# All up chunks of the MLP with stationary activations, their squared results turned by TensorE

## The chip, the cores and the metric

The kernel runs on one core of a Trainium2 chip. The metric is the device time of one execution in microseconds (us), as the median of several runs. The profile is of one further execution. TensorE (PE in the profile) does the matmuls, and its weight loads have rows of their own (PEld); VectorE is DVE, ScalarE is ACT, GpSimd is POOL, SyncE is SP, which issues the loads.

## The reference

Two layers of a decoder trunk over 256 tokens of width 2048. Each layer is a token mixer (one input projection, three kinds of attention, one output projection), a layer norm, an MLP and a second layer norm. The MLP is the part that matters here:

```python
x = layer_norm(ALPHA * x + m, ln1_g[l], ln1_b[l])
hdn = jnp.square(jax.nn.relu(x @ w_up[l]))          # (256, 2048) @ (2048, 8192)
x = layer_norm(ALPHA * x + hdn @ w_down[l], ln2_g[l], ln2_b[l])
```

All of it is float32.

## The kernel before

**Chunks and units.** Every projection is cut into chunks of 512 weight columns over all 2048 rows, 102 chunks in all (51 for each layer). A chunk is 8 units of two 128-row tiles of weights. SP loads a chunk's raw weights in four transfers of 1 MB; each waits until VectorE has split the two units that lay in its place (`load`). ScalarE rounds a unit to a high part (`split_hi`, L768), VectorE subtracts to get a low part (`split_lo`, L1003), and TensorE multiplies high by high, high by low and low by high, which keeps nearly float32 accuracy. The split units lie in a ring of four (`RING`, tiles `w_hi` and `w_lo`): unit u of a chunk can be rounded only when TensorE is through with unit u - 4.

**Two kinds of chunk.** A *feature* chunk has the weights stationary (`feature_unit`, L477 and L481). For each of four groups of 128 columns and each 128-row tile it runs one matmul of 512 columns (the high and the low part of 256 tokens side by side) and one of 256. Results have features on the partitions and take four PSUM banks. ScalarE copies one half of each bank to SBUF (`copy_halves`, L775) and VectorE adds the other. A *token* chunk has the activations stationary (`token_tile`, L496 to L498): for each of two token tiles and each 128-row tile of weights three matmuls of 512 columns. Results have tokens on the partitions and take two banks.

**The MLP.** Its hidden width of 8192 is cut in four quarters. A quarter is 4 up chunks (`UPS`) and 4 down chunks (`N_OUT`), 32 up chunks in the two layers. The down chunks need the squared results with features on the partitions, in `act_b`, split in high and low. A feature chunk gives them so: VectorE adds the halves, squares (`take_hidden`, L1027, L1029), ScalarE rounds (L782), VectorE subtracts (L1034). Only the first up chunk of each layer (`MLP0`) is a token chunk before the change. For it `take_hidden_rows` (L1041, L1043) squares the rows of a token tile into `v_r`, `turn_hidden` (L533) turns them with four 128x128 transposes into the PSUM tile `pa`, and `turned_hidden_hi` (L786) and `turned_hidden_lo` (L1049) split them into `act_b`. `turn_x` (L525) does the same four transposes for the activations between the blocks; `take_x` (L793) and `take_x_lo` (L1064) split those.

**Order.** The order on each engine is written out by hand, unit by unit, and each engine runs its list strictly in that order; semaphores tie the lists together. After a block's layer norm `open_block` runs its first chunk one token tile after the other, with turns in between. In the MLP each engine does the leftovers of chunk c - 1 at given units of chunk c: VectorE took the hidden results at unit 1, and at chunk 1 of the MLP the rows at units 2 and 3.

Of the kernel before, what the change touches and what calls it, by code (L numbers as in the profile page):

```python
# [39 lines left out]
def build(nc, x, w_in, w_out, lam_vecs, a_norm_g, b_norm_g, c_norm_g, idx_k_norm_g, idx_k_norm_b,  # L40
# [57 lines left out]
    for layer in range(DEPTH):  # L98
        KIND += [k for k, _, _ in PROJ] + ["token"] * N_OUT
        WIDTH += [w for _, _, w in PROJ] + [COLS] * (NC - N_PROJ)  # L100
        for quarter in range(QUARTERS):
            KIND += ["token" if quarter == 0 and j == 0 else "feature" for j in range(UPS)] + ["token"] * N_OUT

    CLOSING = [c % NC in (LAST_OUT, LAST_DOWN) for c in range(ALL)]
    OPENING = [c > 0 and c % NC in (0, MLP0) for c in range(ALL)]
# [8 lines left out]
        if kind == "token":  # L114
            order = order[TT:] + order[:TT]
    FEATS = [sum(k == "feature" for k in KIND[:c]) for c in range(ALL)]
    UPS_BEFORE = [sum(KIND[d] == "feature" and d % NC >= MLP0 for d in range(c)) for c in range(ALL)]

    HID_L = QUARTERS * KT - (HC - TT)
    N_SOFT = (G - 1) * TT  # L120

    def x_count(e, t, j):
# [3 lines left out]
    def norm_count(n, t, j):  # L126
        return 2 * LOADS * n + LOADS * t + j + 1

    def hidden_count(layer, quarter, k):

        n = k + 1 if quarter > 0 else TT if k < HC else TT + k - HC + 1
        return layer * HID_L + (quarter * KT - (HC - TT) if quarter > 0 else 0) + n

    with ExitStack() as ctx:
        def sb(name, shape, dt=F32):
# [62 lines left out]
        lam_in = work[:, 4096:4096 + 4 * HD]  # L198
        lam_pairs = lam_in.rearrange("p (m two d) -> p m two d", two=2, d=HD)
        lam_products = work[:, 3072:3072 + 2 * HD].rearrange("p (m d) -> p m d", d=HD)  # L200
        hidden = k_t
        hidden_rows = v_r
        vec = work[:, 0:3072].rearrange("p (h j) -> p h j", h=N_BIAS)

# [15 lines left out]
        mix_ready = sem("mix_ready")  # L220
        rows_relu = sem("rows_relu")
        ht_ps = sem("ht_ps")
        hid_ready = sem("hid_ready")
        b_hi = sem("b_hi")
        b_ready = sem("b_ready")
        y_scaled = sem("y_scaled")
# [232 lines left out]
        def _(pe):  # L459
# [66 lines left out]
                                               y[:, t, (HC * j + i) * P:(HC * j + i + 1) * P], ident[:])  # L526
                last.then_inc(xt_ps, 1)

            def turn_hidden(layer, t):

                pe.wait_ge(rows_relu, TT * layer + t + 1)
                for i in range(HC):
                    last = nc.tensor.transpose(pa[:, t, i * P:(i + 1) * P], hidden_rows[:, t, i * P:(i + 1) * P], ident[:])  # L533
                last.then_inc(ht_ps, 1)
# [115 lines left out]
            def open_block(c, e):  # L650

                for t in range(TT):
                    for u in range(UNITS):
                        if t == 0:
                            pe.wait_ge(lo_ready, c * UNITS + u + 1)
                        if u % 2 == 0:
                            pe.wait_ge(a_ready, x_count(e, t, u // 2))
                        token_tile(c, u, t, act_a)
                        if t == 0:
                            if u == 0:  # L660
                                turn_x(e, 0, LOADS - 1)
                            if u >= UNITS - 2:
                                turn_x(e, 1, u - (UNITS - 2))
                        elif u < 2:
                            turn_x(e, 1, 2 + u)
                        if c % NC == MLP0 and (t, u) == (1, 5):
                            turn_hidden(c // NC, 0)

            def mixer(layer):
                for lc in range(MLP0):  # L670
# [43 lines left out]
            def mlp(layer):  # L714
                for quarter in range(QUARTERS):
                    for j in range(Q_CHUNKS):
                        c = layer * NC + MLP0 + quarter * Q_CHUNKS + j
                        if OPENING[c]:
                            open_block(c, 2 * layer + 1)
                            continue  # L720
                        if CLOSING[c]:
                            close_block(c, 2 * layer + 2)
                            continue
                        for u in range(UNITS):
                            if j < UPS:
                                feature_unit(c, u)
                                if (quarter, j, u) == (0, 1, 1):
                                    turn_hidden(layer, 1)
                                continue
                            if j == UPS:  # L730

                                pe.wait_ge(b_ready, hidden_count(layer, quarter, PAIR * u + 1))
                            token_unit(c, u, act_b)

            def warm(n):
                for _ in range(n):
# [14 lines left out]
        def _(act):  # L751
# [22 lines left out]
                    act.wait_ge(bank_full[b], USES[c][b] + 1)  # L774
                    nc.scalar.activation(half[:, n, :], pw[:, b, SEQ:2 * SEQ], ACT.Copy).then_inc(half_copied, 1)  # L775

            def hidden_hi(c):

                k0 = HC * ((c % NC - MLP0) % Q_CHUNKS)
                for n in range(HC):  # L780
                    act.wait_ge(hid_ready, HC * UPS_BEFORE[c] + n + 1)
                    nc.scalar.activation(act_b[:, k0 + n, 0, :], hidden[:, n, :], ACT.Copy).then_inc(b_hi, 1)  # L782

            def turned_hidden_hi(layer, t):
                act.wait_ge(ht_ps, TT * layer + t + 1)
                nc.scalar.activation(act_b[:, 0:HC, 0, t * P:(t + 1) * P], pa[:, t, :].rearrange("p (i t) -> p i t", i=HC),  # L786
                                     ACT.Copy).then_inc(b_hi, 1)

            def take_x(e, t, j):
# [173 lines left out]
            def mlp(layer):  # L963
                for j in range(QUARTERS * Q_CHUNKS):
                    c = layer * NC + MLP0 + j
                    if OPENING[c]:
                        open_block(c, 2 * layer)
                        continue
                    if CLOSING[c]:
                        close_block(c, 2 * layer + 1)  # L970
                        continue
                    for u in range(UNITS):
                        split_hi(c, u)
                        if j == 1 and u < 2:
                            take_x(2 * layer + 1, 1, 2 + u)
                        if (j, u) == (1, 3):
                            turned_hidden_hi(layer, 0)
                        if (j, u) == (1, 5):
                            turned_hidden_hi(layer, 1)
                        if u == AHEAD - 1 and KIND[c - 1] == "feature":  # L980
                            copy_halves(c - 1)
                            hidden_hi(c - 1)

            for layer in range(DEPTH):
                mixer(layer)
# [8 lines left out]
        def _(dve):  # L994
# [23 lines left out]
                full(c, b)  # L1018
                V.tensor_copy(v_r[:, t, :], pw[:, b, :]).then_inc(bank_free[b], 1)

            def take_hidden(c):

                k0 = HC * ((c % NC - MLP0) % Q_CHUNKS)
                layer, quarter = c // NC, (c % NC - MLP0) // Q_CHUNKS
                for n, b in enumerate(BANKS[c]):
                    dve.wait_ge(half_copied, HC * FEATS[c] + n + 1)
                    V.tensor_tensor(hidden[:, n, :], pw[:, b, 0:SEQ], half[:, n, :], ALU.add).then_inc(bank_free[b], 1)  # L1027
                    dve.wait_ge(bank_free[b], USES[c][b] + 1)
                    V.scalar_tensor_tensor(out=hidden[:, n, :], in0=hidden[:, n, :], scalar=0.0, in1=hidden[:, n, :],  # L1029
                                           op0=ALU.max, op1=ALU.mult).then_inc(hid_ready, 1)  # L1030
                for n in range(HC):
                    k = k0 + n
                    dve.wait_ge(b_hi, hidden_count(layer, quarter, k))
                    V.tensor_tensor(act_b[:, k, 1, :], hidden[:, n, :], act_b[:, k, 0, :].bitcast(F32), ALU.subtract) \  # L1034
                        .then_inc(b_ready, 1)

            def take_hidden_rows(c, t):

                b = BANKS[c][t]
# [4 lines left out]
                dve.wait_ge(bank_free[b], USES[c][b] + 1)  # L1044
                dve.sem_inc(rows_relu, 1)

            def turned_hidden_lo(layer, t):
                dve.wait_ge(b_hi, HID_L * layer + t + 1)
                V.tensor_tensor(act_b[:, 0:HC, 1, t * P:(t + 1) * P], pa[:, t, :].rearrange("p (i t) -> p i t", i=HC),  # L1049
                                act_b[:, 0:HC, 0, t * P:(t + 1) * P].bitcast(F32), ALU.subtract).then_inc(b_ready, 1)  # L1050

            def add_to_y(c, n, t, with_stats):
                b = BANKS[c][t]
# [348 lines left out]
            def mlp(layer):  # L1402
                for j in range(QUARTERS * Q_CHUNKS):
# [6 lines left out]
                        continue  # L1410
                    for u in range(UNITS):
                        split_lo(c, u)
                        if j == 1:
                            if u < 2:
                                take_x_lo(2 * layer + 1, 1, 2 + u)
                            if u == 2:
                                take_hidden_rows(c - 1, 0)
                            if u == 3:
                                take_hidden_rows(c - 1, 1)
                                turned_hidden_lo(layer, 0)  # L1420
                            if u == 5:
                                turned_hidden_lo(layer, 1)
                        elif u == AHEAD - 1 and KIND[c - 1] == "feature":
                            take_hidden(c - 1)
                        elif u == AHEAD - 1:
                            n = j % Q_CHUNKS - 1 - UPS if j % Q_CHUNKS else N_OUT - 1
                            if j == UPS + 1:
                                dve.wait_ge(y_scaled, TT * (2 * layer + 2))
                            for t in range(TT):
                                add_to_y(c - 1, n, t, j > (QUARTERS - 1) * Q_CHUNKS + UPS)  # L1430
# [44 lines left out]
```

## Time and profile before

| what | us |
|---|---|
| median of 3 runs | 2463.78 |
| lowest and highest run | 2461.43, 2467.45 |
| the profiled execution, its own time | 2460.8 |
| its span, first to last instruction | 2458.9 |
| TensorE busy | 2430.1 |
| VectorE busy | 1495.2 |
| ScalarE busy | 1113.8 |
| mean granted TensorE clock | 0.998 |

Busy time counts the instructions that the profiler shows for an engine. Matmuls are pipelined, so the sum of their durations is larger than the time that they take together; how fast TensorE goes is read from the distance between their starts.

### The profile page before, as it was taken

Reading aid. Unit: us, or ns where it says so; the run is one execution under the profiler, and the core shown is the slowest. Engines: PE = TensorE matmul, PEld = TensorE weight load, DVE = VectorE, ACT = ScalarE, POOL = GpSimd, SP = SyncE. Lnnn points to the kernel's source line nnn. Section 1 sums busy time; section 2 is a strip of 40 time slices with the busy share of each in tenths; the row PEclk is TensorE's granted clock in tenths of the full one; section 3 lists DMA queues with packets and bytes.
Section 4 is the critical chain, followed back from the end, with each engine's and each line's share of the span. In section 5 each row is a group of like instructions: output and inputs, shape, how many; then the busy total and the mean of one; then the engine's idle time right before and its main releaser. Section 6 shows DMA issues by size and latency. Waiting matters only on the chain.

```text
span 2458.9 us, 30025 instructions
## 1 busy us (share of the span) xinstructions
PE 2430.1 (99%) x12620; PEld 2066.5 (84%) x12620; DVE 1495.2 (61%) x1966; ACT 1113.8 (45%) x1489; POOL 86.3 (4%) x94
## 2 busy tenths in 40 slices
PE   9999999999999999999999999999999999999997
PEld 8888888878888888888878888888788888888886
DVE  5576666676556556556665766665765555655566
ACT  4445444444345344344444444543453443443443
POOL 3000000030000000000110000000300000000001
PEclk9999999999999999999999999999999999999999
DMA  9545555655665555655555545546555565555553
GB/s 304 171 164 179 170 169 169 229 176 184 214 197 189 189 188 192 199 190 187 175 170 174 172 163 168 169 169 239 171 189 193 184 201 193 188 189 191 193 195 107
DMA packets 229654, 457.94 MB, mean 186 GB/s; under 512 B 7408, under 2 KB 12272, under 8 KB 228368
## 3 DMA queue, kind: packets, MB, share of 16 engines
q1 hardware_dynamic: 227904, 444.89, 54.7%
q0 software_dynamic: 1616, 11.14, 1.2%
q8 instruction: 99, 1.62, 0.3%
q14 instruction: 35, 0.29, 0.0%
HBM read 452.33 MB, written 3.67 MB: 185 GB/s over the span
## 4 chain that ended last, share of the span: by engine, by line
PE 93%; DVE 4%; ACT 2%; issue 0%; DMA 0%; ACTq 0%; DVEq 0%
PE pw L477 33%; PE pw L481 16%; PE pw L496 14%; PE pw L498 14%; PE pw L497 14%; DVE w_lo L1003 1%; PE pa L553 1%; DVE y L1095 1%; PE pa L629 1%; ACT y L876 1%; PE pa L550 1%; DVE act_a L1064 0%; ACT w_hi L768 0%; PE pa L637 0%; DVE act_b L1003 0%
## 5 line engine op out<-in xcount | busy, mean ns | idle before, releaser
L1003 DVE TENSOR_TENSOR w_lo<-raw,w_hi 128x1024 fp32r<-128x1024 f32 (+1 forms) x820 | 987.5, 1221 | 679.8 <-ACT w_hi L768 671.9
L768 ACT ACTIVATE w_hi<-raw 128x1024 fp32r<-128x1024 f32 (+1 forms) x820 | 847.5, 1046 | 996.0 <-PE pw L498 522.0
L477 PE MATMUL pw<-act_a,w_hi 128*128 128x512 f32 x3456 | 1089.2, 396 | 0.0
L481 PEld LDWEIGHTS pw<-act_a,w_lo 128*128 128x128 f32 x3456 | 649.2, 188 | 153.2
L481 PE MATMUL pw<-act_a,w_lo 128*128 128x256 f32 x3456 | 679.1, 278 | 0.0
L477 PEld LDWEIGHTS pw<-act_a,w_hi 128*128 128x128 f32 x3456 | 528.1, 189 | 1.7
L496 PE MATMUL pw<-w_hi,act_b 128*128 128x512 f32 x1216 | 474.3, 390 | 0.1
L498 PE MATMUL pw<-w_hi,act_b 128*128 128x512 f32 x1216 | 473.2, 389 | 0.0
L497 PE MATMUL pw<-w_lo,act_b 128*128 128x512 f32 x1216 | 473.1, 389 | 0.0
L498 PEld LDWEIGHTS pw<-w_hi,act_b 128*128 128x128 f32 x1216 | 228.2, 188 | 47.7
L496 PEld LDWEIGHTS pw<-w_hi,act_b 128*128 128x128 f32 x1216 | 228.2, 188 | 47.5 <-DVE act_b L1253 0.9
L497 PEld LDWEIGHTS pw<-w_lo,act_b 128*128 128x128 f32 x1216 | 228.3, 188 | 46.8
L775 ACT ACTIVATE half<-pw 128x256 f32<-128x256 f32 x216 | 83.0, 384 | 180.2 <-PE pw L481 180.2
L496 PE MATMUL pw<-w_hi,act_a 128*128 128x512 f32 (+1 forms) x336 | 128.0, 381 | 6.8 <-DVE w_lo L1003 5.3
L498 PE MATMUL pw<-w_hi,act_a 128*128 128x512 f32 (+1 forms) x336 | 123.8, 368 | 0.0
L497 PE MATMUL pw<-w_lo,act_a 128*128 128x512 f32 (+1 forms) x336 | 123.7, 368 | 0.0
L1056 DVE TENSOR_TENSOR y<-y,pw 128x512 f32<-128x512 f32 x80 | 55.0, 687 | 105.5 <-PE pw L498 105.5
L433 POOL TENSOR_TENSOR y<-y,work 128x512 f32<-128x512 f32 x30 | 49.4, 1668 | 1529.4 <-DVE y L1095 1529.4
L496 PEld LDWEIGHTS pw<-w_hi,act_a 128*128 128x128 f32 x336 | 63.3, 189 | 21.2 <-DVE w_lo L1003 4.9
L1027 DVE TENSOR_TENSOR k_t<-pw,half 128x256 f32<-128x256 f32 x120 | 50.4, 420 | 47.5 <-ACT half L775 47.5
L498 PEld LDWEIGHTS pw<-w_hi,act_a 128*128 128x128 f32 x336 | 63.3, 188 | 11.0
L497 PEld LDWEIGHTS pw<-w_lo,act_a 128*128 128x128 f32 x336 | 63.4, 189 | 9.8 <-issue 0.5
(151 smaller groups left out, 1101.5 us busy)
## 6 DMA issues: line engine op xcount, KB each, us to landing
raw<-in_w_up_dram SPq DMA_DIRECT2D x128, 1024.0 KB, 5.3
raw<-in_w_down_dram SPq DMA_DIRECT2D x128, 1024.0 KB, 5.1
raw<-in_w_in_dram SPq DMA_DIRECT2D x124, 1024.0 KB, 5.0
raw<-in_w_out_dram SPq DMA_DIRECT2D x32, 1024.0 KB, 5.1
raw<-in_w_in_dram SPq DMA_DIRECT2D x8, 512.0 KB, 10.7
work<-in_ln_g_dram POOLq DMA_DIRECT2D x4, 1024.0 KB, 4.9
work<-in_ln_b_dram POOLq DMA_DIRECT2D x4, 1024.0 KB, 7.5
raw<-in_w_in_dram SPq DMA_DIRECT2D x8, 288.0 KB, 3.2
```

The source lines that it names most:

```text
L433: nc.gpsimd.tensor_tensor(y[:, t, cols], y[:, t, cols], ln_b[:, cols], ALU.add).then_inc(done, 1)
L477: nc.tensor.matmul(pw[:, b, :], hi[:, i, cols], act_a[:, k].rearrange("p a t -> p (a t)"), start=(k == 0), stop=False)
L481: last = nc.tensor.matmul(pw[:, b, SEQ:2 * SEQ], lo[:, i, cols], act_a[:, k, 0, :], start=False, stop=(k == KT - 1))
L496: nc.tensor.matmul(pw[:, b, 0:width], x_hi, hi[:, i, :], start=(k == 0), stop=False)
L497: nc.tensor.matmul(pw[:, b, 0:width], x_hi, lo[:, i, :], start=False, stop=False)
L498: last = nc.tensor.matmul(pw[:, b, 0:width], x_lo, hi[:, i, :], start=False, stop=(k == KT - 1))
L550: last = nc.tensor.matmul(pa[:, 0, h * P:(h + 1) * P], q_t[:, h, 0:P], keys(h)[:, 0:P], start=True, stop=True)
L768: nc.scalar.activation(unit_hi(c, u), raw[:, PAIR * u:PAIR * (u + 1), 0:WIDTH[c]], ACT.Copy) \
L775: nc.scalar.activation(half[:, n, :], pw[:, b, SEQ:2 * SEQ], ACT.Copy).then_inc(half_copied, 1)
L1003: V.tensor_tensor(unit_lo(c, u), raw[:, PAIR * u:PAIR * (u + 1), 0:WIDTH[c]], unit_hi(c, u).bitcast(F32), ALU.subtract).then_inc(lo_ready, 1)
L1027: V.tensor_tensor(hidden[:, n, :], pw[:, b, 0:SEQ], half[:, n, :], ALU.add).then_inc(bank_free[b], 1)
L1056: V.tensor_tensor(piece, piece, pw[:, b, :], ALU.add).then_inc(bank_free[b], 1)
```

## The change

All 32 up chunks become token chunks. `take_hidden`, `hidden_hi`, `hidden_count` and their semaphore go; `take_hidden_rows`, `turn_hidden`, `turned_hidden_hi` and `turned_hidden_lo` serve every up chunk. The leftovers of up chunk c - 1 lie in chunk c (the next up chunk, or the first down chunk): VectorE takes the rows after its splits of units 0 and 1, TensorE turns the two token tiles after units 2 and 3, ScalarE rounds them behind its `split_hi` of units 3 and 4, and VectorE subtracts behind its `split_lo` of units 4 and 5. The turn of the first up chunk's rows that stood in `open_block` goes to the same place.

```diff
-            KIND += ["token" if quarter == 0 and j == 0 else "feature" for j in range(UPS)] + ["token"] * N_OUT
+            KIND += ["token"] * Q_CHUNKS
...
-            def turn_hidden(layer, t):
-
-                pe.wait_ge(rows_relu, TT * layer + t + 1)
+            def turn_hidden(c, t):
+
+                n = TT * ups_before(c) + t
+                pe.wait_ge(rows_relu, n + 1)
+                if n >= TT:
+
+                    pe.wait_ge(b_ready, n + 1 - TT)
                 for i in range(HC):
                     last = nc.tensor.transpose(pa[:, t, i * P:(i + 1) * P], hidden_rows[:, t, i * P:(i + 1) * P], ident[:])
                 last.then_inc(ht_ps, 1)
...
-                        if c % NC == MLP0 and (t, u) == (1, 5):
-                            turn_hidden(c // NC, 0)
...
-                            if j < UPS:
-                                feature_unit(c, u)
-                                if (quarter, j, u) == (0, 1, 1):
-                                    turn_hidden(layer, 1)
-                                continue
-                            if j == UPS:
-
-                                pe.wait_ge(b_ready, hidden_count(layer, quarter, PAIR * u + 1))
-                            token_unit(c, u, act_b)
+                            if j == UPS and u % 2 == 0:
+
+                                pe.wait_ge(b_ready, TT * (ups_before(c - UPS) + u // 2 + 1))
+                            token_unit(c, u, act_a if j < UPS else act_b)
+                            if 1 <= j <= UPS and 2 <= u < 2 + TT:
+                                turn_hidden(c - 1, u - 2)
...
-            def hidden_hi(c):
-
+            def turned_hidden_hi(c, t):
+                act.wait_ge(ht_ps, TT * ups_before(c) + t + 1)
                 k0 = HC * ((c % NC - MLP0) % Q_CHUNKS)
...
-                        if (j, u) == (1, 3):
-                            turned_hidden_hi(layer, 0)
-                        if (j, u) == (1, 5):
-                            turned_hidden_hi(layer, 1)
-                        if u == AHEAD - 1 and KIND[c - 1] == "feature":
-                            copy_halves(c - 1)
-                            hidden_hi(c - 1)
+                        if 1 <= j % Q_CHUNKS <= UPS and 3 <= u < 3 + TT:
+                            turned_hidden_hi(c - 1, u - 3)
...
-                        if j == 1:
-                            if u < 2:
-                                take_x_lo(2 * layer + 1, 1, 2 + u)
-                            if u == 2:
-                                take_hidden_rows(c - 1, 0)
-                            if u == 3:
-                                take_hidden_rows(c - 1, 1)
-                                turned_hidden_lo(layer, 0)
-                            if u == 5:
-                                turned_hidden_lo(layer, 1)
-                        elif u == AHEAD - 1 and KIND[c - 1] == "feature":
-                            take_hidden(c - 1)
+                        if j == 1 and u < 2:
+                            take_x_lo(2 * layer + 1, 1, 2 + u)
+                        if 1 <= j % Q_CHUNKS <= UPS:
+                            if u < TT:
+                                take_hidden_rows(c - 1, u)
+                            if 4 <= u < 4 + TT:
+                                turned_hidden_lo(c - 1, u - 4)
                         elif u == AHEAD - 1:
```

## Rows read from the trace of the kernel before

**Rows 1.** The page: busy time of TensorE, and its granted clock in 40 slices

```profile
PE 2430.1 (99%) x12620; PEld 2066.5 (84%) x12620; DVE 1495.2 (61%) x1966; ACT 1113.8 (45%) x1489; POOL 86.3 (4%) x94
...
PEclk9999999999999999999999999999999999999999
```

**Rows 2.** The page: the chain of work that ended last, by engine

```profile
PE 93%; DVE 4%; ACT 2%; issue 0%; DMA 0%; ACTq 0%; DVEq 0%
```

**Rows 3.** Timeline of ACT: start, duration; two feature chunks, then two down chunks

```profile
573.98 1.06 ACT L768 ACTIVATE w_hi<-raw 128x1024 fp32r<-128x1024 f32 x1 [1.78 <-PE pw L481]
...
596.27 1.06 ACT L768 ACTIVATE w_hi<-raw 128x1024 fp32r<-128x1024 f32 x1 [1.78 <-PE pw L481]
...
618.39 1.06 ACT L768 ACTIVATE w_hi<-raw 128x1024 fp32r<-128x1024 f32 x1 [1.72 <-PE pw L498]
...
640.15 1.06 ACT L768 ACTIVATE w_hi<-raw 128x1024 fp32r<-128x1024 f32 x1 [1.72 <-PE pw L498]
```

**Rows 4.** Timeline of PE: a turn in a stream of token matmuls

```profile
1752.24 0.39 PE L498 MATMUL pw<-w_hi,act_a 128*128 128x512 f32 x1
1752.47 0.60 PE L525 MATMUL pa<-ident,y 128*128 128x128 f32 x4
1752.82 0.48 PE L496 MATMUL pw<-w_hi,act_a 128*128 128x512 f32 x1
...
1755.66 0.39 PE L496 MATMUL pw<-act_b,act_a 128*128 128x512 f32 x1
...
1758.15 0.39 PE L498 MATMUL pw<-act_b,act_a 128*128 128x512 f32 x1
```

**Rows 5.** The instructions of L533, the turns of hidden rows

```profile
L533 PE MATMUL pa<-ident,v_r x16: 272/273/328, 539.4 to 1768.4; 128*128 128x128 f32 x16
```

**Rows 6.** Timeline of PE: the turn inside the opening chunk of the first MLP

```profile
538.19 0.39 PE L498 MATMUL pw<-act_b,act_a 128*128 128x512 f32 x1
...
539.36 0.66 PE L533 MATMUL pa<-ident,v_r 128*128 128x128 f32 x4 [0.79 <-DVEq L1045]
...
540.09 0.39 PE L497 MATMUL pw<-act_b,act_a 128*128 128x512 f32 x1
```

**Rows 7.** Timeline of PE, then of ACT: a turn and what ScalarE does behind it

```profile
507.11 0.60 PE L525 MATMUL pa<-ident,y 128*128 128x128 f32 x4
...
507.75 0.60 ACT L793 ACTIVATE act_a<-pa 128x512 fp32r<-128x512 f32 x1 [0.68 <-PE pa L525]
508.24 2.02 ACT L768 ACTIVATE w_hi<-raw 128x1024 fp32r<-128x1024 f32 x2
```

**Rows 8.** Timeline of DVE: the low split of the unit that ACT rounded at 618.39

```profile
619.48 1.23 DVE L1003 TENSOR_TENSOR w_lo<-raw,w_hi 128x1024 fp32r<-128x1024 f32 x1 [1.55 <-ACT w_hi L768]
```

**Rows 9.** Timeline of DVE, then of PE: TensorE starts again after a wait for VectorE

```profile
1748.39 0.68 DVE L1064 TENSOR_TENSOR act_a<-pa,act_a 128x512 fp32r<-128x512 f32 x1
...
1749.13 0.50 PE L496 MATMUL pw<-w_hi,act_a 128*128 128x512 f32 x1 [0.49 <-DVE act_a L1064]
1749.47 0.40 PE L497 MATMUL pw<-w_lo,act_a 128*128 128x512 f32 x1
```

**Rows 10.** Timeline of DVE: rows squared, the next split, and two adds around a chunk's end

```profile
1757.81 0.68 DVE L1041 TENSOR_SCALAR v_r<-pw 128x512 f32<-128x512 f32 x1
...
1759.35 1.23 DVE L1003 TENSOR_TENSOR w_lo<-raw,w_hi 128x1024 fp32r<-128x1024 f32 x1
...
630.64 0.69 DVE L1056 TENSOR_TENSOR y<-y,pw 128x512 f32<-128x512 f32 x1 [1.84 <-PE pw L498]
631.93 0.69 DVE L1056 TENSOR_TENSOR y<-y,pw 128x512 f32<-128x512 f32 x1 [0.59 <-PE pw L498]
```

**Rows 11.** Groups by line: the work of VectorE and ScalarE on feature results

```profile
L775 ACT ACTIVATE half<-pw 128x256 f32<-128x256 f32 x216 | 83.0, 384 | 180.2 <-PE pw L481 180.2
...
L1027 DVE TENSOR_TENSOR k_t<-pw,half 128x256 f32<-128x256 f32 x120 | 50.4, 420 | 47.5 <-ACT half L775 47.5
```

**Rows 12.** Windows: busy us (x instructions) PE, PEld, DVE, ACT, POOL; clock, DMA share, GB/s

```profile
500.00:512.00 12.00, 12.00 (x61) 9.95 (x60) 10.24 (x15) 8.53 (x13) 7.34 (x4) 1.00 0.02 6
```

More of the change, by code:

```diff
@@ L116, in build @@
     FEATS = [sum(k == "feature" for k in KIND[:c]) for c in range(ALL)]
-    UPS_BEFORE = [sum(KIND[d] == "feature" and d % NC >= MLP0 for d in range(c)) for c in range(ALL)]
-    HID_L = QUARTERS * KT - (HC - TT)
     N_SOFT = (G - 1) * TT
@@ L127, in norm_count, with ups_before @@
         return 2 * LOADS * n + LOADS * t + j + 1
-    def hidden_count(layer, quarter, k):
-        n = k + 1 if quarter > 0 else TT if k < HC else TT + k - HC + 1
-        return layer * HID_L + (quarter * KT - (HC - TT) if quarter > 0 else 0) + n
+    def ups_before(c):
+        layer, m = c // NC, c % NC - MLP0
+        return layer * QUARTERS * UPS + m // Q_CHUNKS * UPS + m % Q_CHUNKS
     with ExitStack() as ctx:
@@ L200, in build @@
         lam_products = work[:, 3072:3072 + 2 * HD].rearrange("p (m d) -> p m d", d=HD)
-        hidden = k_t
         hidden_rows = v_r
@@ L222, in build @@
         ht_ps = sem("ht_ps")
-        hid_ready = sem("hid_ready")
         b_hi = sem("b_hi")
@@ L775, in copy_halves @@
                     nc.scalar.activation(half[:, n, :], pw[:, b, SEQ:2 * SEQ], ACT.Copy).then_inc(half_copied, 1)
-            def hidden_hi(c):
+            def turned_hidden_hi(c, t):
+                act.wait_ge(ht_ps, TT * ups_before(c) + t + 1)
                 k0 = HC * ((c % NC - MLP0) % Q_CHUNKS)
[L780 to L786, printed above, removed]
+                nc.scalar.activation(act_b[:, k0:k0 + HC, 0, t * P:(t + 1) * P], pa[:, t, :].rearrange("p (i t) -> p i t", i=HC),
                                      ACT.Copy).then_inc(b_hi, 1)
@@ L1019, in take_values @@
                 V.tensor_copy(v_r[:, t, :], pw[:, b, :]).then_inc(bank_free[b], 1)
[L1021 to L1035, printed above, removed]
             def take_hidden_rows(c, t):
@@ L1045, in take_hidden_rows, with turned_hidden_lo @@
                 dve.sem_inc(rows_relu, 1)
[L1047 to L1050, printed above, removed]
+            def turned_hidden_lo(c, t):
+                dve.wait_ge(b_hi, TT * ups_before(c) + t + 1)
+                k0 = HC * ((c % NC - MLP0) % Q_CHUNKS)
+                V.tensor_tensor(act_b[:, k0:k0 + HC, 1, t * P:(t + 1) * P], pa[:, t, :].rearrange("p (i t) -> p i t", i=HC),
+                                act_b[:, k0:k0 + HC, 0, t * P:(t + 1) * P].bitcast(F32), ALU.subtract).then_inc(b_ready, 1)
             def add_to_y(c, n, t, with_stats):
```

## Prediction

> **What bounds the kernel now.** I read the page first: TensorE is busy for 2430.1 us of the span, VectorE 61% and ScalarE 45%, and the granted clock is at full speed, the 2.4 GHz level, in all 40 slices [rows 1]. Then the chain of work that ended last: 93% of it is TensorE [rows 2]. So what counts is how long TensorE takes for its stream and how often that stream stops. Work taken from VectorE or ScalarE is worth nothing by itself, and work given to them costs only where TensorE ends up waiting for it. Busy time cannot tell the two kinds of chunk apart, so I then read their pace in the timeline.
>
> **Pace of the two kinds of chunk.** ScalarE may round a unit only when TensorE has left the ring's place, so its roundings tick with TensorE. Over two feature chunks the same unit comes at 573.98 and 596.27: 22.29 us a chunk. Over two down chunks, which are token chunks, at 618.39 and 640.15: 21.76 us, or 2.72 us a unit [rows 3]. Both kinds stream the same columns (64 x (512 + 256) = 96 x 512 = 49,152); the feature chunk does it in 128 matmuls, the token chunk in 96. A moved chunk therefore gains 0.53 us. 30 of the 32 up chunks move: **-15.9 us**. An up chunk reads `act_a` where the down chunk reads `act_b`. Rows 4 shows both sources in one stream, with no difference that would change a term.
>
> **What a turn costs.** Four transposes in a stream of token matmuls: the L498 before starts at 1752.24, the turn at 1752.47, the 24th matmul behind it at 1758.15 [rows 4]. From L498 to L498 that is 5.91 us, and 24 matmuls at 21.76/96 = 0.2267 us take 5.44. The turn costs 0.47 us, though the four last 0.27 us each when taken singly [rows 5]: they overlap. Nothing covers this; TensorE is the bound, and the turns stand in its order. 60 turns are new (two for each of 30 chunks): **+28.2 us**. Bounds: 0.35 us, if only the distance from the turn to the next matmul counted [rows 4]; 1.1 us, if the four went one after the other at their full 0.27. I take 0.47, because it is measured in the surroundings that the new turns will have.
>
> That last bound has an advocate. The Trainium skill (TensorE: Matmul & The Clock Gate, Part 4: PE-mode transpose) gives about 275 ns for a 128x128 transpose in a kernel's context, and says that transposes don't count as activity for the clock gate. By 275 ns each, the 60 turns would cost 66 us instead of 28. The trace has that duration but not that distance between starts, and the distance is what adds up.
>
> **The four old turns.** In each opening chunk the first turn stops TensorE: L498 starts at 538.19, the second matmul behind the turn at 540.09, 1.90 us where two steps of 0.2267 would be 0.45 [rows 6]. It waits there for VectorE's rows, with nothing else queued ahead of it. In the new place the rows are long ready, so its 1.45 us become 0.47; for two layers **-2.0 us**. The second turn of each layer already stands in the stream, inside a feature chunk, and stays at its price. What is late next after the removed stall: the low part of the opening's last activations, which VectorE now writes behind one pair of row operations. By the durations of 0.68 and of 1.54 us from the first row operation to the next split [rows 10] it is ready more than 1 us before its unit. I cost this at nothing; if the cover failed it would be below 1 us, twice.
>
> **What ScalarE's new wait holds up.** This is the term that the change does not name. In a host chunk (the one after an up chunk; 32 of them) ScalarE waits for turn 0 behind unit 2 and for turn 1 behind unit 3. Queued behind those two waits on ScalarE are the roundings of units 4 and 5, behind them VectorE's splits of 4 and 5, and for these TensorE waits. Before, unit 4 could be rounded as soon as unit 0 was done, 8 us ahead. Put turn 0 at time 0:
>
> - From a turn's start to the copy: 507.11 to 507.75, 0.64. From the copy's start to the rounding's: 0.49 [rows 7]. The rounding takes 1.06 [rows 3]; VectorE starts 0.03 behind it (618.39 + 1.06, then 619.48) and takes 1.23 [rows 8]. TensorE starts 0.06 after VectorE is done (1748.39 + 0.68, then 1749.13) [rows 9]. Sum: 3.51 us from a turn to a unit that TensorE can use.
> - A turn and the unit of 12 matmuls behind it take 3.19 us (1752.47 to 1755.66), and the first matmul comes 0.35 after the turn starts [rows 4].
> - Unit 4: wanted at 3.19 + 0.35 = 3.54, ready at 3.51. It fits, by 0.03 us.
> - Unit 5: wanted at 3.19 + 3.19 = 6.38. Its rounding is behind turn 1, so it is ready at 3.19 + 3.51 = 6.70. TensorE stands 0.32 us, and the first step after such a stop is 0.34 instead of 0.23 [rows 9], 0.11 more.
>
> That is 0.43 us in each host chunk, 32 times: **+13.8 us**. Units 6 and 7 have no wait ahead of them and are about 1 us early. Bounds: nothing, if the chain were 0.32 us shorter than these rows say; 0.54, if unit 4 were also late by a trifle and paid its own 0.11 (its delay postpones unit 5, so the two waits don't add).
>
> The other new wait is harmless. VectorE waits for the first result bank before its split of unit 1. The first tile is free about 1.06 us before the chunk ends and the second 0.23 after (630.64 and 631.93 around 631.70) [rows 10]. Row operations and split take 1.54 + 1.23, so unit 1 is there at about 1.7 where 2.72 wants it, and unit 2 at about 4.4 where 5.44 does. With 1 us of cover gone, each would cost up to that lateness per host chunk. The loads behind these splits start some us later than before, with over 10 us to spare: a load of 1 MB waits for a split and is wanted most of a chunk later.
>
> **What leaves VectorE and ScalarE.** For each moved chunk, four half copies of 0.38 us, four adds of 0.42 [rows 11] and three more such groups go; four row operations of 0.68, two copies of 0.60 and two subtractions of 0.68 come [rows 7, 9, 10]. Both engines have less to do. They were not on the path, so this is nothing.
>
> **Sum:** -15.9 + 28.2 - 2.0 + 13.8 = +24.1 us on the profiled execution's 2460.8, so 2484.9. That execution lies 3.0 us under the median of the runs, 2463.8, so I predict **2488 us**, 1.0% slower.
>
> **Rivals.**
>
> 1. *No wait at units 4 and 5.* The terms are then -15.9 + 28.2 - 2.0 = +10.3: 2474 us. For it: unit 5 is late by 0.32 us only, one tenth of the chain's 3.51 us. Against it: each link is a row that hardly varies, and a shorter link has to be found. Chance 0.07.
> 2. *More is late than I see.* Say unit 4 is late by 0.3 us as well and the delay reaches unit 6 or the rows: up to 0.3 us more per host chunk, 10 us, 2498 us. For it: the margin of unit 4 is 0.03 us. Against it: a wait at 4 shortens the one at 5. Chance 0.06.
> 3. *The faster side: a turn is nearly free in its new place*, because its loads and transposes slip under the 512-column matmuls. The sum turns negative by more than 0.3% (7.4 us), if a turn costs under 0.17 us and nobody waits: -15.9 - 2.0 + 60 x 0.17 = -7.7. At 0.1 us it would be 2452 us. Against it: 0.35 us from a turn to the next matmul, eight or more times in the trace, always in the stream. Chance 0.02.
> 4. *Transposes at full length.* 1.1 us a turn: 60 x 0.63 = 38 us more, 2526 us, less the part of the wait that the longer turn hides. Chance 0.02.
> 5. *The clock falls to 1.2 GHz after turns.* In the closing stretch with four turns within 6 us the clock stays at 1.00 [rows 12], and the new turns are two in a chunk of 23 us. If each cost one unit at twice the distance, it would be 60 x 2.7 = 160 us. Chance 0.01. That the change does nothing is not possible, since the program order is fixed.
>
> **How the numbers follow.** The forecast has 0.82, with a range of its own of 2483 to 2494 (the wait per host between 0.32 and 0.54, a turn between 0.44 and 0.49, and the 3 us between profile and median). With part of rivals 1 and 2 the range is 2477 to 2497. 0.3% is about what a measurement of this kernel can tell from no change. Slower by more than that: forecast, rivals 1, 2, 4 and 5, less the chance that rival 1 comes with a smaller turn: 0.94. Within 0.3%: 0.04. Faster: 0.02.
>
> **What the profile after would show.** The distance between roundings in the up chunks should be 21.76 us where there are no turns (first up chunk of a quarter) and 23.1 in a host chunk. `turn_hidden` should have 256 transposes of 0.27 us, no long wait ahead of them, and 0.35 us from each turn to its next matmul. The waits should have a new entry: TensorE's L496 released by VectorE's L1003, 32 times or a little less, about 0.3 us each and about 10 us in all; ScalarE should be waiting for the turns. I am wrong if that entry is missing (rival 1), if it is several times larger (rival 2), or if the matmuls behind a turn follow faster or slower than here.

## The result, and the profile after

The changed kernel takes 2488.05 us (median; 2485.52 to 2488.43), the kernel before 2462.61 beside it: ratio 1.0101, 95% interval 1.0089 to 1.0113. It is 25.4 us, or 1.0%, slower. The profiled execution has a span of 2486.5 us.

The page of the changed kernel, answering to [rows 1] and [rows 2]: busy time by engine, the granted clock, and the chain by engine.

```profile
PE 2453.8 (99%) x11900; PEld 2045.7 (82%) x11900; DVE 1468.1 (59%) x1786; ACT 1055.7 (42%) x1309; POOL 85.8 (3%) x94
...
PEclk9999999999999999999999999999999999999999
...
PE 90%; DVE 5%; ACT 3%; issue 1%; DMA 0%; SPq 0%; ACTq 0%; DVEq 0%
```

VectorE and ScalarE are busy for less time than before, and the kernel is slower. TensorE runs 720 instructions fewer and is busy 24 us longer. The chain says where to look: VectorE and ScalarE together rise from 6% to 8% of it, so TensorE now waits for them somewhere.

The timeline of ScalarE in two host chunks (a host chunk is one in which an up chunk's results are turned), answering to [rows 3] and [rows 7]:

```profile
576.20 0.60 ACT L773 ACTIVATE act_b<-pa 128x512 fp32r<-128x512 f32 x1 [7.54 <-PE pa L531]
576.70 1.05 ACT L761 ACTIVATE w_hi<-raw 128x1024 fp32r<-128x1024 f32 x1
579.41 0.60 ACT L773 ACTIVATE act_b<-pa 128x512 fp32r<-128x512 f32 x1 [1.67 <-PE pa L531]
579.91 3.89 ACT L761 ACTIVATE w_hi<-raw 128x1024 fp32r<-128x1024 f32 x4
...
599.37 0.60 ACT L773 ACTIVATE act_b<-pa 128x512 fp32r<-128x512 f32 x1 [7.54 <-PE pa L531]
```

ScalarE stands idle for 7.54 us ahead of its first copy, then 1.67 ahead of the second, and only behind each copy comes a rounding (L761) of weights that had lain ready all the time. The four merged roundings after the second copy are units 5 to 7 and the next chunk's unit 0, made up in a hurry. From copy to copy (576.20 to 599.37) a host chunk takes 23.17 us; in the second layer it is 23.13 (1808.70 to 1831.83). The forecast was 21.76 + 2 x 0.47 + 0.43 = 23.13.

The timeline of VectorE, then of TensorE, in the same host chunk, answering to [rows 4], [rows 8] and [rows 9]:

```profile
580.99 1.23 DVE L985 TENSOR_TENSOR w_lo<-raw,w_hi 128x1024 fp32r<-128x1024 f32 x1 [1.39 <-ACT w_hi L761]
...
575.57 0.60 PE L531 MATMUL pa<-ident,v_r 128*128 128x128 f32 x4
575.92 0.48 PE L490 MATMUL pw<-w_hi,act_a 128*128 128x512 f32 x1
...
578.78 0.60 PE L531 MATMUL pa<-ident,v_r 128*128 128x128 f32 x4
579.13 0.48 PE L490 MATMUL pw<-w_hi,act_a 128*128 128x512 f32 x1
...
581.73 0.39 PE L492 MATMUL pw<-w_hi,act_a 128*128 128x512 f32 x1
582.27 0.50 PE L490 MATMUL pw<-w_hi,act_a 128*128 128x512 f32 x1 [0.15 <-DVE w_lo L985]
582.61 0.39 PE L491 MATMUL pw<-w_lo,act_a 128*128 128x512 f32 x1
```

From the second turn (578.78) to unit 5 (582.27) are 3.49 us; the forecast's chain of six links had 3.51. Unit 4 did not wait: 12 matmuls lie between the turns and the stream goes on. Unit 5 came 0.54 us after the matmul before it instead of 0.23, and its second step was 0.34. All 32 host chunks have such a gap at unit 5: about 0.54 in the first layer, 0.51 (last host of a quarter 0.47) in the second. The profile shows as idle time 0.15 us of it in twelve host chunks and nothing in the other twenty, because the modelled ends of pipelined matmuls cover the rest. The distance between starts shows it all. The same place in the second layer, in the timeline of TensorE:

```profile
1811.24 0.60 PE L531 MATMUL pa<-ident,v_r 128*128 128x128 f32 x4
...
1814.23 0.39 PE L492 MATMUL pw<-w_hi,act_a 128*128 128x512 f32 x1
1814.74 0.50 PE L490 MATMUL pw<-w_hi,act_a 128*128 128x512 f32 x1
```

From the turn to unit 5 are 3.50 us, as in the first layer. The stop is 0.03 to 0.04 us shorter because the twelve matmuls ahead of it take that much longer (the last starts 2.99 us after the turn, and 2.95 in the first layer).

The instructions of the turns, answering to [rows 5]:

```profile
L531 PE MATMUL pa<-ident,v_r x256: 270/272/273, 552.4 to 2396.5; 128*128 128x128 f32 x128
```

256 transposes, none with idle time ahead of it: the stop of [rows 6] is gone too. The first part of the kernel, which the change does not touch, ran 3.1 us longer in this execution than in the profiled one of before: the first turn of the first closing chunk (the last chunk of the first mixer) starts at 507.11 there [rows 7] and at 510.20 here.

```profile
510.20 0.60 PE L519 MATMUL pa<-ident,y 128*128 128x128 f32 x4
```

Of the 27.6 us between the spans, 24.5 lie behind that point; the forecast was 24.1. The stretch behind that point compares executions more closely than the whole time. The part ahead of it took between 507.1 and 511.6 us in the eleven profiled executions of this document, with the same work in all of them, while the stretch from the first turn of the first MLP's last chunk to that of the second mixer's last chunk, which is the same work in all too, took 504.1 to 504.2 us in each (1222.93 to 1727.04 before, 1238.57 to 1742.73 here).

### The profile page after: what moved, and what is told of

Same layout as the page of the kernel before. It is cut to its first block, busy times and chain, and to the rows that moved or that the text cites. A ratio compares the mean times of both kernels' runs of the same rounds, so it can differ in the third digit from the quotient of the medians.

```text
span 2486.5 us, 28315 instructions
## 1 busy us (share of the span) xinstructions
PE 2453.8 (99%) x11900; PEld 2045.7 (82%) x11900; DVE 1468.1 (59%) x1786; ACT 1055.7 (42%) x1309; POOL 85.8 (3%) x94
## 4 chain that ended last, share of the span: by engine, by line
PE 90%; DVE 5%; ACT 3%; issue 1%; DMA 0%; SPq 0%; ACTq 0%; DVEq 0%
PE pw L490 21%; PE pw L492 21%; PE pw L491 21%; PE pw L471 14%; PE pw L475 7%; DVE w_lo L985 3%; ACT w_hi L761 2%; PE pa L531 1%; PE pa L551 1%; DVE y L1062 1%; PE pa L627 1%; ACT y L863 1%; PE pa L548 1%; DMA raw<-in_w_in_dram 0%; DVE act_a L1031 0%
## 5 line engine op out<-in xcount | busy, mean ns | idle before, releaser
L761 ACT ACTIVATE w_hi<-raw 128x1024 fp32r<-128x1024 f32 (+1 forms) x820 | 843.3, 1045 | 894.1 <-PE pw L492 672.6
L490 PE MATMUL pw<-w_hi,act_a 128*128 128x512 f32 (+1 forms) x1296 | 509.2, 393 | 10.0 <-DVE w_lo L985 7.1
L492 PE MATMUL pw<-w_hi,act_a 128*128 128x512 f32 (+1 forms) x1296 | 498.2, 384 | 0.0
L491 PE MATMUL pw<-w_lo,act_a 128*128 128x512 f32 (+1 forms) x1296 | 497.4, 384 | 0.0
L471 PE MATMUL pw<-act_a,w_hi 128*128 128x512 f32 x1536 | 487.4, 399 | 1.6 <-DVE w_lo L985 1.6
L490 PE MATMUL pw<-w_hi,act_b 128*128 128x512 f32 x1216 | 476.7, 392 | 1.0
L475 PEld LDWEIGHTS pw<-act_a,w_lo 128*128 128x128 f32 x1536 | 289.3, 188 | 68.3
L475 PE MATMUL pw<-act_a,w_lo 128*128 128x256 f32 x1536 | 302.7, 278 | 0.0
L490 PEld LDWEIGHTS pw<-w_hi,act_a 128*128 128x128 f32 x1296 | 243.6, 188 | 69.6 <-DVE w_lo L985 18.3
L492 PEld LDWEIGHTS pw<-w_hi,act_a 128*128 128x128 f32 x1296 | 243.5, 188 | 49.7
L491 PEld LDWEIGHTS pw<-w_lo,act_a 128*128 128x128 f32 x1296 | 243.9, 188 | 45.3 <-issue 0.5
L490 PEld LDWEIGHTS pw<-w_hi,act_b 128*128 128x128 f32 x1216 | 228.2, 188 | 51.4 <-DVE w_lo L985 4.3
L471 PEld LDWEIGHTS pw<-act_a,w_hi 128*128 128x128 f32 x1536 | 235.9, 189 | 2.8 <-DVE w_lo L985 1.7
L773 ACT ACTIVATE act_b<-pa 128x512 fp32r<-128x512 f32 x64 | 38.4, 599 | 305.0 <-PE pa L531 305.0
L1007 DVE TENSOR_SCALAR v_r<-pw 128x512 f32<-128x512 f32 x64 | 44.0, 687 | 111.5 <-PE pw L492 111.5
```

Source lines behind the costliest of these rows:

```text
L471: nc.tensor.matmul(pw[:, b, :], hi[:, i, cols], act_a[:, k].rearrange("p a t -> p (a t)"), start=(k == 0), stop=False)
L475: last = nc.tensor.matmul(pw[:, b, SEQ:2 * SEQ], lo[:, i, cols], act_a[:, k, 0, :], start=False, stop=(k == KT - 1))
L490: nc.tensor.matmul(pw[:, b, 0:width], x_hi, hi[:, i, :], start=(k == 0), stop=False)
L491: nc.tensor.matmul(pw[:, b, 0:width], x_hi, lo[:, i, :], start=False, stop=False)
L492: last = nc.tensor.matmul(pw[:, b, 0:width], x_lo, hi[:, i, :], start=False, stop=(k == KT - 1))
L761: nc.scalar.activation(unit_hi(c, u), raw[:, PAIR * u:PAIR * (u + 1), 0:WIDTH[c]], ACT.Copy) \
```

## The experiments

**Is it ScalarE's list?** Three orders of the same work on ScalarE, all else as in the changed kernel. e1 puts both copies two units later:

```diff
-                        if 1 <= j % Q_CHUNKS <= UPS and 3 <= u < 3 + TT:
-                            turned_hidden_hi(c - 1, u - 3)
+                        if 1 <= j % Q_CHUNKS <= UPS and 5 <= u < 5 + TT:
+                            turned_hidden_hi(c - 1, u - 5)
```

> The changed kernel, but ScalarE copies the turned results behind its roundings of units 5 and 6 instead of 3 and 4; the turns stay where they are. My theory (the wait of unit 5 behind ScalarE's second copy is worth 0.43 us in each of 32 host chunks): 2488.0 - 13.8 = 2474 us, 0.56% under the changed kernel, and no wait of L490 for L985 is left in the host chunks. Rival (the turns alone make the whole difference, at about 0.68 us each, and the wait lies in time that is lost anyway): 2488 us, unchanged.

Measured: 2472.95 us (2471.68 to 2476.81), ratio to before 1.0047, 1.003 to 1.0063. That is 15.1 us under the changed kernel, or 14.0 when each is taken against the kernel before measured beside it (11.4 us over it here, 25.4 there). TensorE goes straight through unit 5; the timeline of TensorE in e1 at the second turn, and at the start of unit 5 (580.90 to 581.35):

```profile
577.95 0.60 PE L531 MATMUL pa<-ident,v_r 128*128 128x128 f32 x4
...
580.90 0.39 PE L492 MATMUL pw<-w_hi,act_a 128*128 128x512 f32 x1
581.12 0.39 PE L490 MATMUL pw<-w_hi,act_a 128*128 128x512 f32 x1
581.35 0.39 PE L491 MATMUL pw<-w_lo,act_a 128*128 128x512 f32 x1
```

e2 moves the second copy alone. e3 moves the first copy alone, to right ahead of the second, so that the rounding of unit 4 no longer stands behind it. The first two added lines are e2, those behind the dots e3:

```diff
-                        if 1 <= j % Q_CHUNKS <= UPS and 3 <= u < 3 + TT:
-                            turned_hidden_hi(c - 1, u - 3)
+                        if 1 <= j % Q_CHUNKS <= UPS and u in (3, 5):
+                            turned_hidden_hi(c - 1, u // 2 - 1)
...
+                        if 1 <= j % Q_CHUNKS <= UPS and u == 4:
+                            for t in range(TT):
+                                turned_hidden_hi(c - 1, t)
```

> The changed kernel, but only the second copy is moved, from behind the rounding of unit 4 to behind that of unit 5. My theory (unit 4 fits by 0.03 us behind copy 0, only unit 5 is late): 2474 us, the same as with both copies moved. Rival (unit 4 is late as well and part of the price is its own): between 2474 and 2488, by what the first copy still costs; at 0.11 us for each host 2478.

> The changed kernel, but both copies stand behind the rounding of unit 4, so that unit 4 is early and unit 5 is still behind copy 1. My theory: unchanged, 2488 us, since unit 5 alone is late. Rival (unit 4 carries the price): 2474 us.

Measured: e2 2472.83 us (ratio 1.0044, 1.0029 to 1.0059), e3 2485.91 us (ratio 1.0101, 1.0086 to 1.0116). Moving the second copy is worth as much as moving both; moving the first alone is worth nothing that the interval would show, and behind the first turn of the first closing chunk the profiles of e3 and of the changed kernel agree to 0.1 us (1976.4 and 1976.3). So the whole price is at unit 5, and the 0.03 us by which the forecast had unit 4 fit were enough.

**The same wait, removed from the other side.** e9 leaves ScalarE and VectorE alone and turns one unit earlier:

```diff
-                            if 1 <= j <= UPS and 2 <= u < 2 + TT:
-                                turn_hidden(c - 1, u - 2)
+                            if 1 <= j <= UPS and 1 <= u < 1 + TT:
+                                turn_hidden(c - 1, u - 1)
```

> The changed kernel, but TensorE turns the two tiles after units 1 and 2 instead of 2 and 3; ScalarE's and VectorE's lists are untouched, and every turn is still done. My theory (what counts is the distance from a turn to the unit behind its copy, now one unit longer): no wait, 2474 us like the kernels with late copies. Rival (the removed wait in those came from some other effect of the order on ScalarE): 2488 us.

Measured: 2472.21 us (2471.12 to 2472.48), ratio 1.0037, 1.0024 to 1.005. No host chunk has a gap at unit 5. Either end of the distance will do; what counts is how far a turn is ahead of the unit whose rounding waits behind its copy.

**Doses.** e8 gives ScalarE one copy more ahead of copy 1:

```diff
+                if t == 1:
+                    nc.scalar.activation(half[:, 0:2, :].rearrange("p i t -> p (i t)"), pa[:, t, :], ACT.Copy)
                 nc.scalar.activation(act_b[:, k0:k0 + HC, 0, t * P:(t + 1) * P], pa[:, t, :].rearrange("p (i t) -> p i t", i=HC),
                                      ACT.Copy).then_inc(b_hi, 1)
```

> The changed kernel with one ScalarE copy more in each host chunk (turned results of tile 1 into an unused tile), right ahead of copy 1 and so ahead of the rounding of unit 5; a copy behind a copy takes 0.49 us from start to start. My theory (unit 5 is late by 0.3 us, and ScalarE's list sets it): 0.49 us more of waiting in each of 32 host chunks, 15.7 us, 2488.0 + 15.7 = 2504 us. Rival (ScalarE has slack there, as its busy share of 42% suggests): 2488 us.

Measured: 2503.86 us (2501.97 to 2507.9), ratio 1.0169, 1.0152 to 1.0186: 15.8 us over the changed kernel. ScalarE is busy for two fifths of the span, and yet 0.49 us more of its work at this place comes out in full, 32 times. Timelines of ScalarE, then of TensorE, in e8:

```profile
578.46 0.60 ACT L774 ACTIVATE half<-pa 128x512 f32<-128x512 f32 x1 [1.67 <-PE pa L531]
578.95 0.59 ACT L775 ACTIVATE act_b<-pa 128x512 fp32r<-128x512 f32 x1
579.43 3.90 ACT L761 ACTIVATE w_hi<-raw 128x1024 fp32r<-128x1024 f32 x4
...
580.77 0.39 PE L492 MATMUL pw<-w_hi,act_a 128*128 128x512 f32 x1
581.80 0.50 PE L490 MATMUL pw<-w_hi,act_a 128*128 128x512 f32 x1 [0.64 <-DVE w_lo L987]
```

The gap at unit 5 is now 1.03 us, 0.49 more than 0.54.

e4 turns one unit later instead (units 3 and 4, ScalarE's list as it was):

```diff
-                            if 1 <= j <= UPS and 2 <= u < 2 + TT:
-                                turn_hidden(c - 1, u - 2)
+                            if 1 <= j <= UPS and 3 <= u < 3 + TT:
+                                turn_hidden(c - 1, u - 3)
```

> The changed kernel, but TensorE turns the two tiles after units 3 and 4 instead of 2 and 3, and ScalarE's list is left as it is. My theory: unit 4 is wanted 0.35 us after the turn starts and ready after 3.51, unit 5 the same behind turn 1, so each waits 3.16 us and pays 0.11 to start again: 32 x 6.5 = 209 us in place of 13.8, about 2683 us. Rival (the roundings are not bound to the turns): 2488 us.

Measured: 2741.17 us (2740.74 to 2741.6), ratio 1.1134. The wait is where it was forecast and as long, but the time is 58 us above it. The timeline of TensorE at a turn and the unit behind it, and two windows, the second over the two waits (busy us (x instructions) of PE, PEld, DVE, ACT, POOL; clock, DMA share, GB/s):

```profile
555.24 0.60 PE L531 MATMUL pa<-ident,v_r 128*128 128x128 f32 x4
558.72 0.79 PE L490 MATMUL pw<-w_hi,act_a 128*128 128x512 f32 x1 [2.89 <-DVE w_lo L985]
559.32 0.63 PE L491 MATMUL pw<-w_lo,act_a 128*128 128x512 f32 x1
559.74 0.63 PE L492 MATMUL pw<-w_hi,act_a 128*128 128x512 f32 x1
...
540.00:555.00 15.00, 15.00 (x67) 12.40 (x67) 4.11 (x5) 0.17 (x1) 0.00 (x0) 1.00 0.75 273
555.00:565.00 10.00, 7.09 (x22) 5.17 (x20) 1.83 (x2) 1.54 (x2) 0.00 (x0) 0.66 0.00 0
```

From turn to unit are 3.48 us. After the stop the matmuls follow every 0.42 us instead of 0.23: the granted clock fell to its lower level, 1.2 GHz, and its mean in that window is 0.66. Between neighbouring token matmuls the whole timeline has 287 steps of 0.35 to 0.45 us here and 12 in the changed kernel. 275 x (0.425 - 0.227) = 54 us, nearly all of the 58. The clock did not fall every time: in 5 of the 32 host chunks, each the first of its quarter, the same two stops left it at full. One of them (turns at 767.55 and 773.94, units at 771.04 and 777.43):

```profile
767.00:777.00 10.00, 4.64 (x24) 3.41 (x22) 2.68 (x3) 3.97 (x6) 0.00 (x0) 1.00 0.00 1
777.00:787.00 10.00, 9.57 (x42) 7.95 (x43) 6.63 (x8) 5.14 (x6) 0.00 (x0) 1.00 0.63 211
```

Why it stayed there is open. The theory of the wait holds; its price as I had it for this run left the clock out.

**What a turn costs.** e5 is e1 with the four transposes of each turn done twice:

```diff
-                for i in range(HC):
+                for i in range(2 * HC):
+                    i = i % HC
                     last = nc.tensor.transpose(pa[:, t, i * P:(i + 1) * P], hidden_rows[:, t, i * P:(i + 1) * P], ident[:])
```

> Both copies late as in the first experiment (2474 us expected for it), and each turn's four transposes are done twice, into the same place. My theory (the price is that of the transposes themselves, some 0.11 us each in a row): 64 more turns x 0.44 = 28 us, 2502 us. Rival (most of the 0.47 us is a fixed price for going from long matmuls to transposes and back): below 64 x 0.15 = 10 us more, 2484 us or less. Transposes one after the other at their full 0.27 us would give 2543 us.

Measured: 2499.31 us (2498.84 to 2499.68), ratio 1.015, 1.0135 to 1.0166: 26.4 us over e1, or 0.41 us for four transposes. In its timeline eight take 0.79 us to the next matmul, where four took 0.35:

```profile
574.29 1.03 PE L532 MATMUL pa<-ident,v_r 128*128 128x128 f32 x8
575.08 0.48 PE L490 MATMUL pw<-w_hi,act_a 128*128 128x512 f32 x1
```

So nearly all of a turn's 0.47 us is the transposes', about 0.11 each, and little of it is a fixed price.

**What the kind of chunk gives.** e6 is e1 without any turn of hidden rows. It leaves the turn out, so its down chunks multiply unturned rows, a different product of the same size:

```diff
                             token_unit(c, u, act_a if j < UPS else act_b)
-                            if 1 <= j <= UPS and 2 <= u < 2 + TT:
-                                turn_hidden(c - 1, u - 2)
...
-                act.wait_ge(ht_ps, TT * ups_before(c) + t + 1)
+                act.wait_ge(rows_relu, TT * ups_before(c) + t + 1)
...
-                nc.scalar.activation(act_b[:, k0:k0 + HC, 0, t * P:(t + 1) * P], pa[:, t, :].rearrange("p (i t) -> p i t", i=HC),
+                nc.scalar.activation(act_b[:, k0:k0 + HC, 0, t * P:(t + 1) * P], hidden_rows[:, t, :].rearrange("p (i t) -> p i t", i=HC),
...
-                V.tensor_tensor(act_b[:, k0:k0 + HC, 1, t * P:(t + 1) * P], pa[:, t, :].rearrange("p (i t) -> p i t", i=HC),
+                V.tensor_tensor(act_b[:, k0:k0 + HC, 1, t * P:(t + 1) * P], hidden_rows[:, t, :].rearrange("p (i t) -> p i t", i=HC),
```

> Both copies late, and the turns are left out: ScalarE and VectorE split the squared rows as they stand, unturned, so the down chunks multiply another matrix of the same size. What is left of the change is the kind of the chunks. My theory: before, less 15.9 us for 30 token chunks in place of feature chunks, less 3.8 us for the four old turns and the stop at two of them (2 x 1.45 + 2 x 0.44): 2462.6 - 19.7 = 2443 us. Rival (token chunks on the activations of the up projection are no faster than feature chunks): 2459 us.

Measured: 2441.88 us (2440.81 to 2443.86), ratio 0.9918, 0.9905 to 0.9932: 20.2 us under before. The token chunks are worth what their pace says: in e6 ScalarE's roundings come every 21.76 us from chunk to chunk, in the up chunks as in the down chunks. e1 less e6 gives the 64 turns: 31.1 us, or 31.6 when each is taken against the kernel before measured beside it, 0.49 us each.

**The old stop alone.** e7 is the kernel before with the first turn of each MLP moved out of the opening chunk, to behind unit 0 of the next:

```diff
-                        if c % NC == MLP0 and (t, u) == (1, 5):
-                            turn_hidden(c // NC, 0)
...
-                                if (quarter, j, u) == (0, 1, 1):
-                                    turn_hidden(layer, 1)
+                                if (quarter, j) == (0, 1) and u < TT:
+                                    turn_hidden(layer, u)
```

> The kernel before, with one edit: the turn in the opening chunk of each MLP moves into the next chunk, behind its unit 0. My theory: the stop of TensorE goes and its 1.45 us become 0.44, twice: 2.0 us less, 2460.6 us. Rival (something else in the opening chunk is late by as much): 2462.6 us, unchanged.

Measured: 2460.18 us, before 2462.06, ratio 0.9996, 0.9987 to 1.0005. The medians differ by 1.9 us where 2.0 were forecast, but the interval holds no change as well: by its time this run is inconclusive. Its trace says more. From the first turn of the first closing chunk (508.48) to the end of the span (2458.3) are 1949.8 us, and in the kernel before 1951.8: 2.0 us less, one execution against one. Its timeline of TensorE has the turn in its new place, 0.36 us ahead of the next matmul:

```profile
508.48 0.60 PE L525 MATMUL pa<-ident,y 128*128 128x128 f32 x4
...
545.33 0.60 PE L533 MATMUL pa<-ident,v_r 128*128 128x128 f32 x4
545.69 0.71 PE L477 MATMUL pw<-act_a,w_hi 128*128 128x512 f32 x2
```

None of the variants that compute the whole is faster than the kernel before by more than its interval. The token chunk gives 0.53 us and its two turns take 0.94; with the wait removed the change still loses 9.5 to 11.4 us (e1, e2, e9).

## Why the prediction was right

| term | forecast, us | by medians, us | in the profiles, us | by |
|---|---|---|---|---|
| 30 chunks of the other kind, old turns and stops removed | -15.9 - 3.8 = -19.7 | -20.2 | -19.9 | e6 against before |
| 64 turns at 0.47 | +30.1 | +31.6 | +30.6 | e1 against e6 |
| wait at unit 5 | +13.8 | +14.0 | +13.8 | changed kernel against e1 |
| sum | +24.2 | +25.4 | +24.5 | changed kernel against before |

The forecast had the same terms in another order, with a sum of 24.1. In the column of medians each kernel is taken against the kernel before measured beside it, and such a difference is good to some 2 us. The column of the profiles uses only the stretch behind the first turn of the first closing chunk, of one execution each. Three kernels without the wait, e1, e2 and e9, agree within 0.4 us there:

| kernel | first turn at | span | stretch behind |
|---|---|---|---|
| before | 507.11 | 2458.9 | 1951.8 |
| e7 | 508.48 | 2458.3 | 1949.8 |
| e6 | 507.50 | 2439.4 | 1931.9 |
| e1 | 509.83 | 2472.3 | 1962.5 |
| e2 | 508.02 | 2470.8 | 1962.8 |
| e9 | 508.10 | 2470.5 | 1962.4 |
| e3 | 511.58 | 2488.0 | 1976.4 |
| changed kernel | 510.20 | 2486.5 | 1976.3 |
| e8 | 508.72 | 2501.4 | 1992.7 |

That the forecast of 2488 us met the median of 2488.05 is in part luck: it started from a median before of 2463.8, and the one measured beside the changed kernel is 2462.6, so that the forecast difference was 24.1 us where 25.4 were measured. What is not luck is the sum of the terms, each met within 0.5 us in the profiles.

- *Pace.* Right: the gain per chunk came from the distance between roundings in [rows 3]; e6 confirms it together with the old turns.
- *The turn.* Right, and by the right mechanism: the distance between starts, not the duration. e5 adds that the price goes with the number of transposes. The bound by full durations is excluded: 64 x 1.1 us would have been 70 us where e1 less e6 is 31. The Trainium skill's 275 ns (TensorE: Matmul & The Clock Gate, Part 4: PE-mode transpose), which the page gives as a duration, measured with bf16 tiles, agrees with the duration of 272 ns for the float32 tiles here. Taken as a price in a stream, it would make an estimated 1.1 us a turn, more than double what e1 less e6 shows; the measurement decides.
- *The wait behind ScalarE's copies.* Right in place (unit 5, not unit 4, shown by e2 and e3), in cause (e1, e9, e8) and nearly in size. From the gaps in the profile it is 16 x (0.54 - 0.23) + 16 x (0.50 - 0.23) + 32 x 0.11 = 12.8 us. From turn to turn, which takes in the slower steps behind the stop too, a host chunk is 23.16 us in the first layer and 23.13 in the second where e1 has 22.71: 16 x 0.45 + 16 x 0.42 = 13.9 us, as the medians and the profiles have it. The difference between the layers doesn't belong to them: e3 has gaps of 0.51 us in the first layer and 0.54 in the second. What differs is the steps behind a turn: behind some they take 0.03 to 0.04 us longer than behind others, and why is open.
- *The old stop.* 2.0 us forecast, 2.0 between the profiled executions of e7 and of the kernel before; the medians can't separate that from nothing.
- *How it would show.* I expected some 10 us of waiting in the list of waits, 32 entries of about 0.3 us booked to the split. That was right in kind and wrong in form. The waits of L490 for the split in the changed kernel, then in e1 (us in total, times, longest):

```profile
PE pw L490 <- DVE w_lo L985: 7.1, 20, 1.0
PEld pw L490 <- DVE w_lo L985: 22.6, 36, 1.4
...
PE pw L490 <- DVE w_lo L985: 4.8, 7, 1.0
PEld pw L490 <- DVE w_lo L985: 4.5, 4, 1.4
```

The 32 new waits are there in the weight loads, 36 against 4, with 18.1 us in total; in the matmuls only 13 and 2.3 us are new. Neither sum is the price of 13.9 us. The gaps between starts were the better witness.

- *Costed at nothing.* The row operations ahead of unit 1, the later loads and the lighter VectorE and ScalarE cost and gave nothing that shows: the host chunk's 23.13 to 23.17 us leave no room for it. VectorE had unit 1's split done at 592.19, and TensorE came to that unit at 593.29.

The rivals fall as follows. No wait (rival 1, 2474 us) is what e1, e2 and e9 are, not the changed kernel. More is late (rival 2): no second gap is in the host chunk. Nearly free turns (3) and turns at full length (4): 0.41 to 0.49 us by two experiments. The clock after turns (5) stayed at its upper level; it fell in e4, after stops of three microseconds and not after transposes.

## What to carry to other kernels

When engines run hand-written lists, a wait is priced by what stands behind it in its own list. Follow each new wait to the next instruction that the bounding engine needs, add the links (here 3.5 us from turn to unit), and compare with when it is wanted; moving a 0.6 us copy by one unit was worth 14 us on an engine that is idle for more than half the time. Count what a matmul or a transpose costs by the distance between starts in the stream it will stand in. And a layout that saves instructions is only a gain if the turn that it makes necessary is cheaper than the saving: here 0.53 us against 0.94. To compare profiled executions, take a stretch that begins where the kernels begin to differ: here such stretches agreed within 0.4 us where the time ahead of them varied by over 4.

## What the runs showed of the hardware

- The price of stops is not linear. Stops of 0.3 us (changed kernel) and 0.8 us (e8) left the granted clock at full; two stops of over 3 us in a host chunk (e4) brought it down to 1.2 GHz behind one or both of them in 27 of 32 host chunks, some 275 matmuls and 54 us in all.
- Four float32 transposes between 512-column matmuls cost 0.47 us with all that follows, and four more behind them 0.41. The first matmul behind them comes 0.35 us after the first transpose, the next step is 0.31 to 0.32 instead of 0.227, and up to nine further steps, of 0.22 to 0.24 us, add 0.01 behind some turns and 0.05 behind others. So a turn costs 0.46 or 0.49 us, 0.47 in the mean (e1).
- After waits of 0.3 and of 0.8 us for its weights TensorE's first step is 0.34 us instead of 0.23.
